# A hybrid decoder layer: a third place for split weights in the chunks, one stream buffer fewer, five places in the output projection, and the first units in a new order

### What is the reference?

```python
h = x + hybrid_mixer(rmsnorm(x, g1), ...)     # three branches, merged by sigmoid gates, times w_o
h = h + conv_glu_ffn(rmsnorm(h, g2), ...)     # up, convolution of 3 taps, silu(gate) * up, down
return rmsnorm(h, norm_f)

# hybrid_mixer:
proj = xn @ w_in                              # about 7,700 columns
qkv_a = silu(causal_dwconv(qkv_a, conv_qkv))  # 4 taps; heads of 128, q and k normalised
oa = gated_delta_rule(qa, ka, va, g, beta)    # a recurrence, computed here in 4 chunks of 128 tokens
yb = (b_gate * causal_dwconv(c_gate * h, conv_sc)) @ w_br_b
oc = forgetting_attention(qc, kc, vc, logf)
return (ga * ya + gb * yb + gcg * yc) @ w_o
```

### What was edited?

Five things are changed together:

1. The ring has 6 buffers (`RING`), and the projections have a third place for split weights: places 0, 1 and 6, used two at a time in the first eight units and three at a time from piece A_FK on. Splits are put one piece earlier relative to their use (`n + 3`). Piece A_FK + 2 is wholly VectorE's and is split between the last unit and the first gap. The extra buffers join at halves 19, 29 and 40 (before: 20, 30 and 41).
2. `w_o` has five places, and the down projection 15 (before 4 and 13); two of the `w_o` splits move ahead of a turn of its input.
3. Squares of x: ScalarE makes all four pairs of blocks, with the splits of piece 1 between the second and the third, VectorE makes all three additions, and GpSimd has no part of it.
4. In the first units: `norm_sums`, `norm_row`, `narrow_columns` and `narrow_turn` come later in TensorE's order; the low parts of piece 2 are made before VectorE waits for `norm_sums`; ScalarE copies the narrow products after the tanh of unit 1, not of unit 0.
5. `WARM` is 7 (before 4).

```diff
-WARM = 4
-RING = 7
+WARM = 7
+RING = 6
...
-MORE = {2 * G_C + RING + 1: RING + 2, 2 * G_BR - 2: RING, 2 * G_O + 3: RING + 1}
+MORE = {2 * G_C + RING + 1: RING + 2, 2 * G_BR + RING - 9: RING, 2 * G_O + RING - 4: RING + 1}
...
-DVE_LOW = [*range(A_FK + 2), *range(P_LATE, len(PIECES))]
+DVE_LOW = [*range(A_FK + 3), *range(P_LATE, len(PIECES))]
...
-PLACE = [p % 2 for p in range(P_LATE)] + [n % 4 for n in range(P_DN - P_LATE)]
+PLACE = [p % 2 if p < A_FK else (p - A_FK) % 3 for p in range(P_LATE)] + [n % 5 for n in range(P_DN - P_LATE)]
-DOWN_PLACES = 13
+DOWN_PLACES = 15
-        w_h = [sb(f"w_h{n}", [P, KT * P], F32R) for n in range(2)]
+        w_h = [sb(f"w_h{n}", [P, KT * P], F32R) for n in (0, 1, 6)]
-                            p = PIECE0[a] + n + 2
+                            p = PIECE0[a] + n + 3
...
             def early_gap(u):
                 def gap(q):
-                    if u == 1 and q == 2:
+                    if u == 1 and q == 3:
                         norm_sums()
-                    if u == 2 and q == 0:
+                    if u == 2 and q == 2:
                         norm_row()
-                    if u == 2 and q == 2:
+                    if u == 3 and q == 0:
                         narrow_columns()
-                    if u == 3 and q == 2:
+                    if u == 4 and q == 0:
                         narrow_turn()
...
-            for hf in range(2):
-                hi(1, hf)
-            for k in (4, 6):
+            for k in (0, 2, 4, 6):
+                if k == 4:
+                    for hf in range(2):
+                        hi(1, hf)
                 act.activation(x_sq[:, k:k + 2, :], x_in[:, k:k + 2, :], ACT.Square).then_inc(sig["xsq_act"], 1)
...
-                if u == 0:
+                if u == 1:
                     act.wait_ge(sig["nar_mm"], 1)
                     act.copy(nar[0:2 * NARROW, :], fb[2][0:2 * NARROW, :]).then_inc(sig["nar_ok"], 1)
...
-            for c in (0, 1):
-                pool.wait_ge(xin[c], 16)
-                pool.tensor_tensor(x_sq[:, 2 * c:2 * c + 2, :], x_in[:, 2 * c:2 * c + 2, :], x_in[:, 2 * c:2 * c + 2, :],
-                                   ALU.mult).then_inc(sig["xsq_pool"], 1)
...
+            lo(2)
             dve.wait_ge(sig["rstat_mm"], 1)
...
             for u in range(2 * H):
                 scaled(u)
-                lo_first(u + 2)
+                if u:
+                    lo_first(u + 2)
...
             silu(2 * H - 1)
+            lo(A_FK + 2)
...
-                if n:
-                    lo_late(2, 3)
+                lo_late(4 if n else 2, 5 if n else 4)
                 dve.wait_ge(sig["mgt_ok"], n + 1)
```

More of the change, by code:

```diff
@@ L143 @@
     "warm_ok": "zeros to warm up on", "v_chain": "VectorE's own: links of chains of small steps",
-    "xsq_pool": "GpSimd: squares, twice, the first half's added, high part of the narrow weights", "xsq_act": "squares by ScalarE",
+    "wsh_ok": "high part of the narrow weights", "xsq_act": "squares by ScalarE",
     "xsum_ok": "all squares added to two tiles",
@@ L238, in build @@
         c_tok, ch_tok, b_tok, z_th = o_a, o_b, oaT[:, :, :].rearrange("p h c -> p (h c)"), zs
-        w_h = [sb(f"w_h{n}", [P, KT * P], F32R) for n in range(2)]
-        w_l = [sb(f"w_l{n}", [P, KT * P], F32R) for n in range(2)]
+        w_h = [sb(f"w_h{n}", [P, KT * P], F32R) for n in (0, 1, 6)]
+        w_l = [sb(f"w_l{n}", [P, KT * P], F32R) for n in (0, 1, 6)]
         (x_in, fk, fvt, mg, mg2, u_sb, rf_row, rf_diag, ysum) = overlay(
@@ L1147, in _ @@
             act.activation(oaT[:, :, :], four(gb[1]), ACT.Copy, scale=gn_half[:, 0:1]).then_inc(sig["oat_ok"], 1)
-            hi_late(0, 2)
+            hi_late(0, 4)
             for n in range(2):
@@ L1152, in _ @@
                 if n == 0:
-                    hi_late(2, 3)
-            hi_late(3, 8)
+                    hi_late(4, 5)
+            hi_late(5, 8)
             def squares(n, f):
@@ L1193, in _ @@
             pool.memset(nar[:, :], 0.0).then_inc(sig["warm_ok"], 1)
-            for c in (0, 1):
-                pool.wait_ge(xin[c], 16)
-                pool.tensor_tensor(x_sq[:, 2 * c:2 * c + 2, :], x_in[:, 2 * c:2 * c + 2, :], x_in[:, 2 * c:2 * c + 2, :],
-                                   ALU.mult).then_inc(sig["xsq_pool"], 1)
-            pool.wait_ge(sig["xsq_pool"], 2)
-            pool.tensor_tensor(x_sq[:, 0:2, :], x_sq[:, 0:2, :], x_sq[:, 2:4, :], ALU.add).then_inc(sig["xsq_pool"], 1)
             pool.wait_ge(sig["ws_in"], 16)
             high = ws2[:, :, 0:NARROW]
-            pool.tensor_copy(high, ws[:, :, :]).then_inc(sig["xsq_pool"], 1)
-            pool.wait_ge(sig["xsq_pool"], 4)
+            pool.tensor_copy(high, ws[:, :, :]).then_inc(sig["wsh_ok"], 1)
+            pool.wait_ge(sig["wsh_ok"], 1)
             pool.tensor_tensor(ws2[:, :, NARROW:], ws[:, :, :], high.bitcast(F32), ALU.subtract).then_inc(sig["ws2_ok"], 1)
@@ L1343, in _ @@
             dve.wait_ge(sig["xsq_act"], 2)
+            dve.tensor_tensor(x_sq[:, 0:2, :], x_sq[:, 0:2, :], x_sq[:, 2:4, :], ALU.add)
+            dve.wait_ge(sig["xsq_act"], 4)
             link(dve.tensor_tensor(x_sq[:, 4:6, :], x_sq[:, 4:6, :], x_sq[:, 6:8, :], ALU.add))
-            dve.wait_ge(sig["xsq_pool"], 3)
             dve.tensor_tensor(x_sq[:, 0:2, :], x_sq[:, 0:2, :], x_sq[:, 4:6, :], ALU.add).then_inc(sig["xsum_ok"], 1)
+            lo(2)
             dve.wait_ge(sig["rstat_mm"], 1)
@@ L1486, in _ @@
                     silu(u - 1)
-                lo_second(u + 2)
+                if u:
+                    lo_second(u + 2)
                 if u == 2 * H - 1:
@@ L1683, in _ @@
                     .then_inc(sig["mgl_ok"], 1)
-            lo_late(3, 8)
+            lo_late(5, 8)
             def half_of(n):
```

### What does the profiler show before the change?

How to read it: one execution, slowest core, us unless ns; L and a number is a source line. 1 busy time by engine, 2 the same in 40 slices (tenths; PEclk the granted TensorE clock), 3 DMA queues, 4 the chain that set the end, 5 groups by cost and what they waited for, 6 DMA issues and landing times.

```text
span 427.7 us, 6219 instructions; the slowest of 8 cores (423.9 to 427.7 us)
## 1 busy us (share of the span) xinstructions
PE 396.3 (93%) x2254; PEld 322.3 (75%) x2254; DVE 287.2 (67%) x620; ACT 179.7 (42%) x368; POOL 135.0 (32%) x122
## 2 busy tenths in 40 slices
PE   5889999689999999899989799999989999999992
PEld 2666888568888888678868588854569999999860
DVE  2955999895457755857849667365662635389995
ACT  3712544332352437666746367612520000035661
POOL 2410012235743265759966468500000000000000
PEclk9598999999999999999989699999999999999997
DMA  7998222022071205865759565699879888898700
GB/s 199 296 331 294 99 100 98 0 100 98 2 243 54 98 2 197 273 230 148 218 164 287 160 195 167 221 312 313 287 233 333 290 297 294 295 289 298 261 0 25
DMA packets 13095, 83.41 MB, mean 195 GB/s; under 512 B 1542, under 2 KB 1798, under 8 KB 3594
## 3 DMA queue, kind: packets, MB, share of 16 engines
q1 hardware_dynamic: 13066, 83.02, 59.4%
HBM read 82.76 MB, written 0.26 MB: 194 GB/s over the span
## 4 chain that ended last, share of the span: by engine, by line
PE 68%; DVE 18%; POOL 6%; issue 3%; ACT 2%; DMA 2%; SPq 0%; DVEq 0%; ACTq 0%; POOLq 0%
PE acc L901 18%; PE acc L529 5%; PE acc L505 4%; PE acc L506 4%; PE acc L507 4%; PE acc L475 4%; PE acc L477 4%; PE acc L476 4%; DVE w_l L1308 3%; POOL w_l L1190 3%; PE gb L921 3%; PE gb L922 2%; DVE cy L1358 2%; PE gb L675 2%; DMA x_in<-xT_in 2%
## 5 line engine op out<-in xcount | busy, mean ns | idle before, releaser
L937 ACT CAST w_h<-ring 128x512 fp32r<-128x512 f32 x148 | 88.9, 618 | 84.8 <-PE acc L507 39.4
L1190 POOL TENSOR_TENSOR w_l<-ring,w_h 128x512 fp32r<-128x512 f32 x52 | 73.5, 1417 | 51.0 <-ACT w_h L937 50.6
L1308 DVE TENSOR_TENSOR w_l<-ring,w_h 128x512 fp32r<-128x512 f32 x66 | 59.4, 905 | 33.8 <-ACT w_h L937 33.5
L901 PE MATMUL acc<-r,ring 128*128 128x128 f32 x576 | 65.5, 275 | 0.0
L901 PEld LDWEIGHTS acc<-r,ring 128*128 128x128 f32 x576 | 64.9, 192 | 0.0
L505 PE MATMUL acc<-w_h,xw_h 128*128 128x512 f32 x96 | 44.6, 465 | 6.9 <-DVE w_l L1308 4.6
L475 PE MATMUL acc<-xg_h,w_h 128*128 128x512 f32 x112 | 47.2, 421 | 2.1 <-DVE w_l L1308 2.1
L477 PE MATMUL acc<-xg_h,w_l 128*128 128x512 f32 x112 | 44.5, 397 | 0.0
L476 PE MATMUL acc<-xg_l,w_h 128*128 128x512 f32 x112 | 44.4, 396 | 0.0
L506 PE MATMUL acc<-w_l,xw_h 128*128 128x512 f32 x96 | 39.2, 408 | 0.0
L507 PE MATMUL acc<-w_h,xw_l 128*128 128x512 f32 x96 | 39.0, 407 | 0.0
(11 more groups left out here) (323 smaller groups left out, 745.5 us busy)
## 6 DMA issues: line engine op xcount, KB each, us to landing
ring<-wstream_in SPq DMA_DIRECT2D x65, 1024.0 KB, 6.1
rows_ring<-wstream_in SPq DMA_DIRECT2D x5, 1024.0 KB, 6.5
xw_ring<-wstream_in SPq DMA_DIRECT2D x4, 1024.0 KB, 6.4
x_in<-xT_in SPq DMA_DIRECT2D x4, 512.0 KB, 8.9
ring<-wstream_in SPq DMA_DIRECT2D x2, 512.0 KB, 9.7
msk<-masks_in SPq DMA_DIRECT2D x1, 832.0 KB, 16.4
xres<-xres_in SPq DMA_DIRECT2D x1, 264.0 KB
gf<-gf_in SPq DMA_DIRECT2D x1, 264.0 KB
```

The source lines that it names most:

```text
L901: mm = pe.matmul(acc[a % 2][:, c:c + P], w[:, at_w:at_w + P], r32[:, k * ROWS:k * ROWS + P], start=k == 0, stop=k == KT - 1)
L937: act.copy(high_of(p, hf), piece_raw(p, hf)).then_inc(sig["hi_ok"], 1)
L1190: pool.tensor_tensor(low_of(p, 1), piece_raw(p, 1), high_of(p, 1).bitcast(F32), ALU.subtract)\
L1308: dve.tensor_tensor(low_of(p, 0), piece_raw(p, 0), high_of(p, 0).bitcast(F32), ALU.subtract)\
```

### How fast was the old version?

| | us |
|---|---|
| three timed runs, median (lowest to highest) | 428.5 (428.22 to 430.33) |
| the profiled execution, its own time | 429.46 |
| span of its slowest core (core 2), first to last instruction | 427.7 |
| spans of the eight cores | 423.9 to 427.7 |
| busy on core 2: TensorE / VectorE / ScalarE / GpSimd | 396.3 / 287.2 / 179.7 / 135.0 |

### What was expected?

TensorE bounds the kernel, busy 396.3 of core 2's 427.7 us; less 5.6 (opening), 6.8 (chunks) and 2.9 (clock) gives a span of 412.4, plus 1.8 an execution of 414.2, forecast as 414.0, range 410.5 to 420.

### Faster or slower?

The edit saved 2.8% of the run time.

The changed kernel is faster: the ratio to the kernel before is 0.9722 (95% interval 0.9701 to 0.9742). On the 428.5 us that the prediction started from this is 416.6 us; the medians of the runs compared are 417.84 and 429.89 us. The forecast was 414.0 with a range of 410.5 to 420. In some executions two or more cores run at a lower clock throughout (near 0.92 in the changed kernel) and set the time; those are left out of the ratios and of the medians, and where a profile fell into one, only its cores 0 to 5 are read.

A forecast was written before the change was run, and what follows sets the result against it.

The forecast's parts named there:

- The copy of the narrow products: Opening: ScalarE's copy, moved behind unit 1, no longer holds piece 3's high part and VectorE; minus 4.9 us, lower end 4.0.
- Two low parts leave the path: Opening: two of VectorE's low parts no longer stand between `scaled(0)` and `taps(0)`; minus 0.4 us (0 to 0.66).
- Up to `scaled(0)`: Opening: squares off GpSimd, the new order and the warm-up together; minus 0.3 us, ends plus 1.8 and minus 1.0.
- The warm-up: Opening: a longer warm-up ends near 9.5 to 10 us, so the first units run at clock 1.00, not 0.50.
- The chunks: Chunks: splits one gap earlier cover TensorE's waits for low parts at L505; minus 6.8 us, nothing at worst.
- The clock: Chunks: without stalls TensorE keeps its full clock on core 2; minus 2.9 us (0 to 4).
- Priced at nothing: Piece A_FK + 2's low part, `w_o` splits (`mgT_l` 1.0 us late, covered), fewer ring buffers, down projection places: no cost.
- The signs: Right: `rows(0)` at 72 to 73, no L505 low-part wait over 0.5 us; wrong: 1 to 3 us at chunk steps.
- A: Rival, 16%: chunk waits only move, through GpSimd's backlog or the row steps; half of 6.8 and 2.9 lost, 419 us.
- B: Rival, 13%: the opening gains 1 us, not 5.6, through the warm-up's clock or late `narrow_columns`; 419 us.
- C: Rival, 4%: nothing carries, A and B in full; within 0.5%, 428 us.
- D: Rival, 5%: the up projection becomes bound by its loads with a buffer fewer; slower, 431 us.

The follow-up runs named there:

- warm4: The changed kernel with a warm-up of 4 matmuls in place of 7; ratio 0.9713 to the kernel before.
- fk2_pool: The changed kernel with the second low part of piece A_FK + 2 on GpSimd, not on VectorE; ratio 0.9696 to the kernel before.
- lo_last: The changed kernel with VectorE's low parts last in each gap of the chunks, not first; ratio 0.9817 to the kernel before.
- ring6: The kernel before with a ring of 6 buffers and nothing else; ratio 0.9996 to the kernel before.
- wo4: The changed kernel with four places in the output projection and its splits as before; ratio 0.9722 to the kernel before.

### Why was the prediction right, and where it was wrong?

The time lies in the range and within 2.6 us of the forecast, but its largest term of the opening stood on the wrong engine.

- **The copy of the narrow products, minus 4.9**: wrong, and beyond its lower end of 4.0. The step that failed is "VectorE is what is late from there on". The 4.88 us of idling are real and were removed as forecast, but alone they give nothing (1.0003), since TensorE is busy without a gap from 32.8 to the end of its products and VectorE then waits for it. The one wait of 1.08 us at `rows(0)` was the evidence that I put on VectorE's account; behind TensorE's last statistics there stands only a short chain (from L585 to `rows(0)` 4.3 us before, 4.7 after).
- **Two low parts leave the path, minus 0.4**: the size was right for VectorE (`taps(0)` moved by the 0.7 of `scaled(0)` less 0.3), and the meaning was missed. Made early they let TensorE start unit 2 without the norm. With the order of its steps this gives 2.4 us.
- **Up to `scaled(0)`, minus 0.3**: plus 0.7 on core 2, minus 0.5 on average of the eight, all inside the ends. What the squares' move gives on its own, 0.8 us of mean span, comes from TensorE's clock and an earlier first unit, to which the sum gave nothing. The contention is borne out (2.10 and 2.86 us for an `xg_l`, 0.71 without GpSimd), but its second half lay beside GpSimd's addition and not beside the square.
- **The warm-up**: the clock came as forecast (1.00), but most of its rise is there with 4 matmuls too (0.92 in warm4), and its worth was nothing.
- **The sum of the opening** was 5.6 and came to 4.7 on core 2 (4.4 on average). That it came near is luck: the 4.9 and the 4.7 are made of different things, as the windows at the end of this section show.
- **The chunks, minus 6.8**: mis-sized. The waits at L505 fell by 6.2 of 7.2 on core 2, but TensorE's idle time in the chunks by only 3.8 (windows over the whole stretch: 202.33 less 190.54 busy is 11.8 before, 195.71 less 187.75 is 8.0 after), and by 3.0 on core 4. Among what took their place: xi in chunk 0 (1.06, the extra low part, shown by fk2_pool), xt at the start of chunks 2 and 3 (0.7 each; in chunk 2 not a matter of the low part of its gap, by lo_last), 0.9 at L728 in chunk 2 that the profile ties to no engine, and 0.66 at L505 in chunk 3, since a low part made a gap of 2.9 us earlier did not quite cover 2.93. "No chunk step is later for it" was wrong for chunk 0, and the wait of 0.70 for xi in chunk 1, which both kernels have, does come from the low parts ahead of it (lo_last).
- **The clock, minus 2.9**: right in kind and size, by the traces; no run tests it alone. 6.6 measured less 3.8 of idle time leaves 2.8 on core 2. Chunk 3 took 56.6 us on core 2 before and 54.0 on core 4, with the same waits, and takes 52.4 on every core now. In the changed kernel the chunks past the first run at 1.00, and the spans of the cores lie 2.1 us apart, not 3.8. Chunk 0 of core 2 has a new spell at the lower clock (46.5 us, 45.7 on core 4).
- **Priced at nothing**: right for the ring (ring6), for the up and down projection, and for `w_o` in sum (wo4), where `mgT_l` came 1.15 us late, near the 1.0 worked out. Wrong for the low part of piece A_FK + 2: it does not fall into VectorE's waiting but into chunk 0, for 0.85 us.
- **The signs**: one that the forecast named as a sign of being wrong did show, a wait of over 1 us at a chunk step (1.06 at L675), and one low part's wait at L505 was 0.66, where none over 0.5 was to be. The others came as named, with `rows(0)` at 72.3 to 73.6.
- **The rivals**: A was half true: a third of the 9.7 us was lost and not a half, but by VectorE's steps, and neither by an empty third place nor by the row steps. B, C and D did not come, though B had doubted the right term.
- **The arithmetic**: the ends 411 and 418 are counted from 413.2, the forecast's lower figure, and the rivals from 414.2; from 414.2 the ends would be 412 and 419. The measured time lies inside either way.

What the 4.7 us of the opening are made of, on core 2, from `norm_sums` to `rows(0)`, in the kernel before and in the changed kernel:

```profile
24.34:78.07 53.73, 50.01 (x241) 39.36 (x239) 42.56 (x100) 20.96 (x36) 7.47 (x14) 0.97 0.48 165
```

```profile
24.36:73.39 49.03, 46.90 (x234) 37.35 (x234) 42.28 (x100) 20.15 (x35) 7.46 (x14) 1.00 0.46 154
```

`norm_sums` begins at the same time in both, but six products that stood behind it are now done before it (1.4 us at 0.23 each). TensorE idles for 2.1 us and not for 3.7. And the spell at the lower clock that it had behind the wait of 2.11 us, from 33.8 us on, is gone (1.7 us).

### What carries over to other kernels?

Before an idle stretch of one engine is given a price, look at the bounding engine from there to the next place where it waits: if it has no gap, the idle time is slack, and the edit is worth nothing alone (here 4.88 us gave 0); it may still be needed once another edit moves the bounding engine ahead. Waits of one kind that are removed in a chain of several engines come back in part (here 2.4 of 6.2 us on core 2, 3.2 on core 4) as waits for the next thing in the chain, so each needs its own look at what is late next. Work put "between" two phases of a program should be looked for in the order of its engine: if the engine is late there, it lands in the next phase.

### What did the runs show of the hardware?

VectorE's `xg_l` of 128 x 512, which reads two operands in SBUF, takes 0.71 us alone; beside GpSimd's square it took 2.10 and beside GpSimd's addition 2.86, both of 128 x 1024. Each of the two ended 0.54 to 0.55 us after GpSimd's instruction did, as if it had stood still until then. The Trainium skill's rule ("SBUF — State Buffer", section "Who interferes with whom") gives this case, and the low part of 1.76 us beside GpSimd's own, which ended 0.55 us after it, is another.

On core 2 TensorE's clock stood at 0.50 from 10 to 20 us in the kernel before, where the engine had idled for 3.57 us ahead of its first unit and for 0.88 within it; in the changed kernel it had idled for 0.81 us ahead of it, and the clock was 1.00, through waits of 0.77, 1.06 and 1.18 us. The full clock was worth nothing there (warm4), since TensorE waited longer for its inputs.
